# Weight slots of a two-block layer kernel placed at eight offsets modulo 512 bytes

## The edit

`w_hi` gets 8 more columns per slot and `w_lo` 24, which are never used, and `w_lo` is put at a multiple of 512 plus 128. The slots of `w_hi` then begin at 0, 32, 64 and 96 modulo 512, those of `w_lo` at 128, 224, 320 and 416. `w_raw` stays. Everything behind is 1,024 bytes further on, so its offsets modulo 512 are as before.

```diff
     w_raw = place("w_raw", [P, RING, SLAB], F32)
-    w_hi = place("w_hi", [P, RING, SLAB], F32R)
-    w_lo = place("w_lo", [P, RING, SLAB], F32R)
+    w_hi = place("w_hi", [P, RING, SLAB + 8], F32R)[:, :, 0:SLAB]
+    top[0] = (top[0] + 511) // 512 * 512 + 128
+    w_lo = nc.alloc_sbuf_tensor_at("w_lo", [P, RING, SLAB + 24], F32R, offset=top[0])[:, :, 0:SLAB]
+    top[0] = (top[0] + RING * size_of(SLAB + 24) + 511) // 512 * 512
     h = place("h", [P, MT, D], F32)
```

## The program it belongs to

```python
# first block (xn, hn: normed activations)
u  = xn @ w_in                        # 1024 x 7168
ya = chunked_band_attention(q, k, v, rel_table) @ w_attn_out
yb = (rg_lru(conv(xr)) * gelu(gr)) @ w_rnn_out
h  = h + (g_a * ya + g_b * yb) @ w_o
h  = h + (silu(g) * up) @ w_ffn_out   # g, up = split(hn @ w_ffn_in), 2816 wide each
h  = rmsnorm(h, final_norm_g)
# second block
h  = h + 0.5 * rms_norm(swiglu(rms_norm(h), ffn1_w_gu, ffn1_w_down))
z  = rms_norm(h) @ w_in_2             # 1024 x 1952
h  = h + rms_norm(concat(neighbourhood_attention(z), latent_attention(z)) @ w_out)
h  = h + rms_norm(swiglu(rms_norm(h), ffn2_w_gu, ffn2_w_down))
```

## The kernel as it stood

| | before |
|---|---|
| time, median of 2 runs | 944.27 us (944.06 to 944.48) |
| the profiled execution: span | 942.5 us |
| TensorE matmul busy | 934.1 us (99%) |
| VectorE busy | 506.8 us (54%) |
| ScalarE busy | 494.6 us (52%) |
| GpSimd busy | 282.8 us (30%) |
| mean granted TensorE clock | 0.999 |
| DMA | 169.36 MB, mean 180 GB/s |

### One profiled run, no edit

The page is one execution under the profiler, slowest core; times in us unless marked ns, Lnnn a source line. Parts: engine busy times, 40 slices in busy tenths (PEclk is TensorE's granted clock), DMA queues, the critical chain, the costliest instruction groups (busy, mean ns, idle before and its releaser), DMA issues.

```text
span 942.5 us, 14135 instructions
## 1 busy us (share of the span) xinstructions
PE 934.1 (99%) x4854; PEld 786.1 (83%) x4854; DVE 506.8 (54%) x845; ACT 494.6 (52%) x797; POOL 282.8 (30%) x140
## 2 busy tenths in 40 slices
PE   9999999999999999999999999999999999999997
PEld 8999977788888888888888888888889878888886
DVE  6868967755654434523733443456486864333323
ACT  6688456644454444444644444447364664444441
POOL 0000000000144444444244444654450044444442
PEclk9999999999999999999999999999999999999999
DMA  8755575355556666786666665655512356565661
GB/s 256 243 179 179 176 232 185 114 173 185 170 180 185 183 190 212 253 228 188 203 188 188 183 192 187 219 160 159 174 62 90 112 164 191 188 190 182 179 198 69
DMA packets 132788, 169.36 MB, mean 180 GB/s; under 512 B 16731, under 2 KB 88446, under 8 KB 132614
## 3 DMA queue, kind: packets, MB, share of 16 engines
q1 hardware_dynamic: 132582, 168.67, 57.7%
q10 hardware_dynamic: 160, 0.07, 0.0%
HBM read 167.61 MB, written 1.10 MB: 179 GB/s over the span
## 4 chain that ended last, share of the span: by engine, by line
PE 97%; ACT 1%; DVE 1%; issue 1%; DVEq 0%; POOLq 0%; POOL 0%; ACTq 0%
PE acc L872 26%; PE acc L874 26%; PE acc L873 26%; PE tp L948 5%; PE acc L930 3%; PE acc L932 3%; PE acc L934 3%; PE acc L1279 1%; PE acc L1016 1%; PE sc L1234 1%; PE sc L1084 1%; PE tp L1103 1%; PE sc L1224 0%; DVE w_lo L1364 0%; PE sc L966 0%
## 5 line engine op out<-in xcount | busy, mean ns | idle before, releaser
L513 ACT ACTIVATE w_hi<-w_raw 128x1024 fp32r<-128x1024 f32 x300 | 317.2, 1059 | 345.6 <-PE acc L874 311.1
L2007 POOL TENSOR_TENSOR w_lo<-w_raw,w_hi 128x1024 fp32r<-128x1024 f32 x106 | 257.5, 2429 | 547.5 <-ACT w_hi L513 547.4
L1364 DVE TENSOR_TENSOR w_lo<-w_raw,w_hi 128x1024 fp32r<-128x1024 f32 x194 | 246.5, 1275 | 267.9 <-ACT w_hi L513 267.0
L872 PE MATMUL acc<-w_hi,xt_hi 128*128 128x512 f32 x704 | 279.8, 397 | 0.6 <-DVE w_lo L1364 0.3
L874 PE MATMUL acc<-w_lo,xt_hi 128*128 128x512 f32 x704 | 274.5, 390 | 0.0
L873 PE MATMUL acc<-w_hi,xt_lo 128*128 128x512 f32 x704 | 274.1, 389 | 0.0
L872 PEld LDWEIGHTS acc<-w_hi,xt_hi 128*128 128x128 f32 x704 | 132.2, 188 | 30.9 <-issue 4.4
L874 PEld LDWEIGHTS acc<-w_lo,xt_hi 128*128 128x128 f32 x704 | 132.1, 188 | 28.2
L873 PEld LDWEIGHTS acc<-w_hi,xt_lo 128*128 128x128 f32 x704 | 132.4, 188 | 25.6
L872 PE MATMUL acc<-w_hi,hid_hi 128*128 128x512 f32 x264 | 103.3, 391 | 0.0
L874 PE MATMUL acc<-w_lo,hid_hi 128*128 128x512 f32 x264 | 102.8, 389 | 0.0
(11 more groups left out here) (218 smaller groups left out, 953.4 us busy)
## 6 DMA issues: line engine op xcount, KB each, us to landing
w_raw<-in_ffn_w_gu SPq DMA_DIRECT2D x172, 256.0 KB
w_raw<-in_w_in SPq DMA_DIRECT2D x68, 512.0 KB
w_raw<-in_w_ffn_in SPq DMA_DIRECT2D x88, 256.0 KB
w_raw<-in_ffn_w_down SPq DMA_DIRECT2D x44, 512.0 KB
w_raw<-in_w_ffn_out SPq DMA_DIRECT2D x22, 512.0 KB
w_raw<-in_w_rnn_out SPq DMA_DIRECT2D x8, 512.0 KB
w_raw<-in_w_attn_out SPq DMA_DIRECT2D x8, 512.0 KB
w_raw<-in_w_o SPq DMA_DIRECT2D x8, 512.0 KB
```

The costliest lines, as they stand in the source:

```text
L513: act.activation(w_hi[:, b, :], w_raw[:, b, :], ACT.Copy).then_inc(hi_done[b], 1)
L872: pe.matmul(o, hi[:, k, rows], wh, start=first and n == 0, stop=False)
L1364: dve.tensor_tensor(w_lo[:, b, :], w_raw[:, b, :], w_hi[:, b, :].bitcast(F32), ALU.subtract).then_inc(lo_done[b], 1)
L2007: pool.tensor_tensor(w_lo[:, b, :], w_raw[:, b, :], w_hi[:, b, :].bitcast(F32), ALU.subtract).then_inc(lo_done[b], 1)
```

## A guess before measuring

The prediction took the kernel to be bound by TensorE alone where the change acts. It summed 944.3 + 0 (slot writes) + 0 (TensorE's own reads) to about 944.5 us, range 939 to 951.

## Measured

New time over old: 1.0106, so slower.

| | before | after |
|---|---|---|
| time, median (lowest to highest) | 944.27 us (944.06 to 944.48) | 954.50 us (954.46 to 954.55) |
| the profiled execution: time, span | not given, 942.5 us | 954.55 us, 952.8 us |
| TensorE matmul busy | 934.1 us | 944.7 us |
| mean granted TensorE clock | 0.999 | 1.000 |
| VectorE, ScalarE, GpSimd busy | 506.8, 494.6, 282.8 us | 506.2, 495.1, 281.7 us |

The change made the kernel 1.1% slower: ratio 1.0106, 95% interval 1.0076 to 1.0135. That is 10.2 us, and it lies above the stated range of 939 to 951 us.

A forecast was written before the change was run, and what follows sets the result against it.

The forecast's parts named there:

- the path is TensorE's alone: Where the change acts, TensorE alone bounds the kernel: the chain of waits lies on it for 97% of the span.
- faster or slower writes of the slots cost nothing: ScalarE, VectorE and GpSimd writing slots: a tenth more or less in each changes only idle time, 0 us.
- a TensorE step would change by -1 to +2 ns: TensorE's reads of the weight slots: some 3,200 steps, 3.2 us per ns on each; most likely no change.
- those 5 ns: Spare slab pair at offset 128 stepped at 232 ns, slots at 0 at 227; ascribed to surroundings, not address.
- The slower side: Slot reads: offsets of 32 and 96 bytes add more; 3,200 steps grow 6 to 7 ns; over 2% slower: 0.04.
- The faster side: Slot reads: sharing offset 0 stretches steps from 227 to 229 ns and above; some 6 us back, 938 us.

## Review

### Why the prediction was wrong

The kernel took 954.5 us; predicted were 944.5 us, 939 to 951, with no change as the likeliest.

**The main cause.** TensorE has two reads of its own under way at a time: the operand that streams, in most stages 512 columns of a weight slot, and the tile of activations that it loads as weights for the next product. Its step, the time from the start of one 512-column product to the start of the next, depends on the distance between the offsets of those two modulo 256 bytes. It settles at 226.7 ns where the distance is 0, as it was nearly everywhere before, and averages 229 to 233 ns a slot at the other distances tried. The change took the distance away from 0 in all but one of the eight slots. On average over 3,076 steps it cost 3.8 ns each, 11.8 us, less 1.7 us from 256-column products that got shorter. The proof is a pair of runs. With all weight slots at 32 and the activations at 0 the kernel took 960.6 us. With the activations also at 32 it took 945.9 us, though the weight slots, the streamed operand, lay at the same offset as in the slow one.

**That the path is TensorE's alone: right.** Its chain was 97% of the span before and 98% after, and nothing new waits on another engine.

**That faster or slower writes of the slots cost nothing: not put to the test.** The writes did not change: 1,059 and 1,060 ns a slab for ScalarE, 2,429 in both for GpSimd, 1,275 and 1,270 for VectorE.

**That a TensorE step would change by -1 to +2 ns, most likely 0: wrong; this is the step that failed.** It was +3.8 ns. The prediction had the right quantity, and the old trace held the evidence. The spare slab pair at offset 128 stepped at 232 ns where the slots at 0 stepped at 227. It put those 5 ns down to the surroundings, because slots at offset 0 stepped at 229 to 233 ns elsewhere too. The trace shows what those were: after a pause of TensorE's stream up to nine steps, in most cases five or nine, are uneven, 224 to 240 ns, and then the stream settles at 226.7. From 135 to 192 us, and just before the spare pair, there are only 6 to 12 products between pauses, too few to settle. The eleven steps that the prediction took for the spare pair stand behind such a pause too:

```profile
757.02 0.50 PE L872 MATMUL acc<-aux_hi,xt_hi 128*128 128x512 f32 x1 [0.18 <-DVE xt_lo L1797]
```

So a part of those 5 ns may have been the pause: in most long stretches at offset 0 the eleven steps behind one average 229 to 231 ns. What sets the pair apart is that it does not settle. In its other stretch of 512 columns, which begins at 749.86 us with the seventh product behind a pause, the twelve steps still average 231.7 ns. In the run with the activations moved to 64, without a change to the pair, they fell to 229.0. So the pair's longer step did belong to the address, or rather to a distance. Steps behind a pause had been compared with settled ones, and how much of the 5 ns was the pause stays open.

**The slower side that the prediction named, all 5 ns belonging to the address, 965 us: the right mechanism, too large.** Two of the four slots of the ring took 2 ns more, not 6. The 256-column products of the first stage, for which the prediction had no term, gained 1.7 us. Where all slots had one bad distance, 32, the kernel came to 960.6 us.

**The faster side, that a shared offset 0 stretches the steps: the opposite is true.** The common offset is the fast case for 512 columns. Only the 256-column products went the way of this rival, from 119.9 to 117.6 ns.

The Trainium skill, page "SBUF — State Buffer", section "Who interferes with whom", gives TensorE two read ports, one for the streamed operand and one for the weight load, calls them independent, and says that TensorE and ScalarE never wait on anyone. As to the other engines the runs agree: the pattern of steps does not depend on what these write. As to TensorE's own two reads they do not: the distance between the two addresses alone moved the kernel from 945.9 to 960.6 us, and the measurement decides.

**What stays open.** The experiments show that the distance matters, not how. Whether the two reads collide in a bank of the memory was not shown. Nor is the time of a mix of distances explained. With only the low parts moved the kernel took 957.0 us, with only the high parts 955.2, with both 954.5. The parts do not add: a product beside one of another distance can slow down even at distance 0. And one distance need not have one step: the spare pair, 128 ahead of the tile loaded in both kernels, stepped at 231.7 ns before and at 233.3 ns after.

### What to carry to other kernels

Where TensorE streams without a pause, in 512-column fp32r products, place the streamed operand and the operand that it loads as weights at the same offset modulo 256 bytes: in these runs a wrong distance cost up to 1.7% of the kernel. With the low parts 256 bytes off the rest the time was that of before (944.3 against 944.4 us), and with slots and main activations at 32 it was 945.9. Other types were not tried, and products of 256 columns ran a little faster at other distances. Read such effects from the start-to-start step of settled stretches and by buffer, not from busy time or from steps right behind a pause: a tensor that already lies at another offset is an experiment that the old trace has made for you.

### What the runs showed of the hardware that was not expected

- Where all products around have one distance, settled 512-column fp32r steps average 226.7 ns at distance 0, 233.3 with the streamed operand 32 ahead of the loaded one or 64 behind it, 229.0 with it 64 ahead. In cycles of 2.4 GHz, the level that was granted (1.00 in these stretches), these are 544, 560 and 549.6. Beside low parts at distance 0, high parts 64 ahead stepped at 235.3 ns.
- For 256 columns distance 0 is not the best: 120.0 ns, against 118.3 with the loaded tile 32 ahead, 117.8 with it 64 behind, and 113.3 ns (272 cycles) in slot 2 of the kernel after, where it lay 64 ahead modulo 256. Whether that can be had on purpose was not tried.
- After a pause TensorE's stream at distance 0 takes up to ten products to settle: the first step is over 300 ns in nearly all cases, and up to nine more are uneven, 224 to 240 ns, before 226.7.
